# The start of an input projection: three weight chunks' low parts on GpSimd, and the first tile's turn taken in halves

**Trace summary.** One profiled execution on the slowest core, in us unless ns is written; L12 is line 12 of the kernel. 1 busy time (PEld: TensorE's weight loads), 2 busy tenths in 40 slices (PEclk: granted clock), 3 DMA queues, 4 the chain that ended last, 5 costly groups with the idle time before them and its releaser, 6 DMA issues. The chain is left out here.

```text
span 1290.8 us, 21839 instructions
## 1 busy us (share of the span) xinstructions
PE 1172.9 (91%) x7334; PEld 1053.8 (82%) x7334; DVE 900.6 (70%) x1440; ACT 701.9 (54%) x1318; POOL 387.4 (30%) x451
## 2 busy tenths in 40 slices
PE   5999998899999999989999926999999999999960
PEld 4999997688888888877888716999999999999960
DVE  7655543588878778775455784777777777777757
ACT  4222223576777677672223234677766766777636
POOL 1322210247440000003234142333444343334327
PEclk9999999999999999989999957999999999999995
DMA  8244476832321013038554716888888988878748
GB/s 306 85 163 162 145 256 200 266 135 73 113 65 50 8 34 122 14 104 235 187 166 161 251 77 214 274 272 254 288 273 270 276 284 279 269 254 281 215 125 329
DMA packets 161590, 243.06 MB, mean 188 GB/s; under 512 B 13280, under 2 KB 123456, under 8 KB 161536
## 3 DMA queue, kind: packets, MB, share of 16 engines
q1 hardware_dynamic: 151456, 206.97, 48.0%
q0 software_dynamic: 10080, 35.40, 10.1%
HBM read 180.16 MB, written 62.18 MB: 188 GB/s over the span
## 5 line engine op out<-in xcount | busy, mean ns | idle before, releaser
L2315 PE MATMUL ps_gate_up<-xT_hi_lo,w_hi 128*128 128x384 f32 x889 | 259.2, 355 | 0.0
L2316 PE MATMUL ps_gate_up<-xT_hi_lo,w_lo 128*128 128x192 f32 x889 | 222.7, 251 | 0.0
L2316 PEld LDWEIGHTS ps_gate_up<-xT_hi_lo,w_lo 128*128 128x128 f32 x889 | 169.4, 191 | 0.6
L2315 PEld LDWEIGHTS ps_gate_up<-xT_hi_lo,w_hi 128*128 128x128 f32 x889 | 167.3, 188 | 0.7
L2226 DVE TENSOR_TENSOR w_lo<-w_raw,w_hi 128x2048 fp32r<-128x2048 f32 x63 | 143.9, 2284 | 0.0
L999 DVE TENSOR_REDUCE neg_max<-ps_scores 128x1 f32<-128x1024 f32 (+1 forms) x80 | 97.7, 1222 | 49.0 <-PE ps_scores L76 48.9
L913 ACT ACTIVATE probs<-ps_scores,neg_max 128x512 f32<-128x512 f32 x160 | 109.1, 697 | 20.4 <-DVE neg_max L999 17.4
L2057 POOL TENSOR_TENSOR d_wait_carrier<-d_zero 128x1 f32<-128x1 f32 x79 | 35.9, 454 | 275.6 <-PE ps_xT L2305 143.8
L2165 ACT ACTIVATE w_hi<-w_raw 128x2048 fp32r<-128x2048 f32 x62 | 118.3, 1909 | 0.0
L901 ACT ACTIVATE pT_hi<-ps_probsT 128x512 fp32r<-128x512 f32 x160 | 88.1, 598 | 53.3 <-PE ps_probsT L1130 51.7
L1007 DVE TENSOR_TENSOR pT_lo<-ps_probsT,pT_hi 128x512 fp32r<-128x512 f32 x160 | 102.2, 679 | 2.8 <-ACT pT_hi L901 2.6
(11 more groups left out here) (323 smaller groups left out, 3256.1 us busy)
## 6 DMA issues: line engine op xcount, KB each, us to landing
w_raw<-in_w_down SPq DMA_DIRECT2D x32, 1024.0 KB, 6.3
hen_windows_then_w_o_raw<-in_w_gate SPq DMA_DIRECT2D x16, 1024.0 KB, 5.3
hen_windows_then_w_o_raw<-in_w_up SPq DMA_DIRECT2D x16, 1024.0 KB, 5.3
w_raw<-in_w_gate SPq DMA_DIRECT2D x16, 1024.0 KB, 11.5
w_raw<-in_w_up SPq DMA_DIRECT2D x16, 1024.0 KB, 10.3
scratch_x<-x SPq DMA_DIRECT2D x24, 512.0 KB, 2.7
scratch_v<-v_out SPq DMA_DIRECT2D x12, 512.0 KB, 6.1
v_hi_lo<-scratch_v SPq DMA_DIRECT2D x8, 768.0 KB, 4.7
```

The costliest lines, as they stand in the source:

```text
L2315: nc.tensor.matmul(ps[:, 0:2 * N], w_hi[chunk][:, at], xT[:, k, :], start=k == 0, stop=False)
L2316: nc.tensor.matmul(ps[:, 0:N], w_lo[chunk][:, at], xT[:, k, 0:N], start=False, stop=False)
```

**Timings so far.**

| | before |
|---|---|
| median of 3 | 1294.82 us (1294.02 to 1297.4) |
| profiled execution's own time, and its span | 1292.65 us, span 1290.8 us |
| busy share of TensorE / VectorE / ScalarE / GpSimd | 91% / 70% / 54% / 30% |
| 0 to 10 us: TensorE / VectorE / ScalarE / GpSimd busy, DMA share | 0.00 / 3.61 / 1.28 / 1.86 us, 0.72 |
| 10 to 18 us | 3.31 / 7.83 / 5.73 / 1.61 us, 1.02 |
| 18 to 21 us | 3.00 / 3.00 / 2.68 / 0.00 us, 1.02 |
| 21 to 29.1 us | 6.99 / 7.60 / 3.17 / 0.00 us, 1.00 |
| 29.1 to 35 us | 5.87 / 4.79 / 0.85 / 4.46 us, 0.41 |

**Computes.**

```python
x = _layer_norm(x, ln_in_g, ln_in_b)            # before the layer, rows of 1024
...
proj = jnp.einsum('bsd,df->bsf', x, w_in)       # w_in: 1024 x 1184
# 1184 columns = 512 pooled inputs | 384 query latents | 256 key-value latents | 32 rope
pool_out = _pool_mixer(proj[..., :o1], w_pool, pool_scale)
attn_out = _mla(proj[..., o1:o2], proj[..., o2:o3], proj[..., o3:], q_norm_g, w_uq, kv_norm_g, w_ukv)
mix = jnp.einsum('bsm,md->bsd', jnp.concatenate([pool_out, attn_out], axis=-1), w_o)
x = _layer_norm(DEEPNORM_ALPHA * x + mix, ln1_g, ln1_b)
x = _layer_norm(DEEPNORM_ALPHA * x + _expert_choice_ffn(x, w_router, w_gate, w_up, w_down), ln2_g, ln2_b)
```

**Change tried.**

- The low parts of chunks 2, 4 and 6 of `w_in` are taken by GpSimd, counted by a semaphore of their own; the others stay on VectorE. Whoever needs a chunk's low part (TensorE, and SyncE before it loads over the raw buffer) waits on the one that makes it.
- VectorE takes the first tile's rest by halves, with the rests of chunks 0 and 1, ahead of the second tile's `centre_first`; the rest of chunk 3 now stands between `centre_first` and `finish_first` of the second tile.
- ScalarE rounds the first half of the first tile ahead of chunk 0, and the second tile after chunk 6.
- TensorE begins the latents of tile 0 with the first half, and transposes the second tile after four of the eight chunks.
- SyncE issues chunks 5 and 6 one place earlier, ahead of its wait for the centred tile and the load of the tile that follows.

```diff
@@ -147,9 +147,18 @@
 
         N_BLOCKS = N_TILES // 2
         PAIRS = N_BLOCKS // 2
-        X0T_AFTER = (0, 3)
+        RESTS_ON_POOL = (2, 4, 6)
+        RESTS_ON_VECTOR = tuple(c for c in range(KD + KVT_) if c not in RESTS_ON_POOL)
+        TURN_SECOND_AFTER = 3
         SPLIT = Q_RANK
         LAST = N_BLOCKS - 1
+
+        def wait_w_lo(eng, c):
+
+            if c in RESTS_ON_POOL:
+                eng.wait_ge(w_lo_by_pool, RESTS_ON_POOL.index(c) + 1)
+            else:
+                eng.wait_ge(w_lo_done, RESTS_ON_VECTOR.index(c) + 1)
 
         v_rows = late.last_v_rows = [f32(v_out[:, s, :, :, :].rearrange("p h a v -> p (h a v)")) for s in range(2)]
         late.done_with = [x.num for x in m.sems]
@@ -164,7 +173,7 @@
 
             def load_w(c):
                 if c >= RING:
-                    sp.wait_ge(w_lo_done, c - RING + 1)
+                    wait_w_lo(sp, c - RING)
                 if c < KD:
                     sp.dma_start(w_raw[:, c % RING, :], dram["w_in"][c * P:(c + 1) * P, :]).then_inc(w_loaded[c % RING], 16)
                 else:
@@ -178,9 +187,9 @@
             for c in range(RING):
                 load_w(c)
             for s in range(2):
+                load_w(RING + s)
                 sp.wait_ge(x_centred, s + 1)
                 load_x(dram["x_sample"][(2 + s) * P:(3 + s) * P, :], s)
-                load_w(RING + s)
             load_w(RING + 2)
             sp.dma_start(rope_cos[:, :, :], dram["rope_cos"]).then_inc(consts_loaded, 16)
             sp.dma_start(rope_sin[:, :, :], dram["rope_sin"]).then_inc(consts_loaded, 16)
@@ -277,6 +286,9 @@
             pool.wait_ge(filled, 4)
             for s in range(2):
                 reciprocal_std(0, s)
+            for c in RESTS_ON_POOL:
+                pool.wait_ge(w_hi_done, c + 1)
+                pool.tensor_tensor(w_lo[:, c, :], w_raw[:, c % RING, :], f32(w_hi[:, c, :]), ALU.subtract).then_inc(w_lo_by_pool, 1)
             pool.wait_ge(ln_loaded, 16)
             reciprocal_std(1, 0)
 
@@ -301,8 +313,8 @@
 
         @block.scalar
         def _(act):
-            def round_x0T(j, s, slot):
-                for h in range(2):
+            def round_x0T(j, s, slot, halves=range(2)):
+                for h in halves:
                     act.wait_ge(tr_done, 2 * (2 * j + s) + h + 1)
                     act.activation(x0T_hi[slot][:, 4 * h:4 * h + 4, s * P:(s + 1) * P],
                                    ps_tr[h][:, :].rearrange("p (k t) -> p k t", t=P), ACT.Copy).then_inc(tr_hi_done, 1)
@@ -314,10 +326,13 @@
                 else:
                     act.activation(wv_hi[:, c - KD, :], w_raw[:, c % RING, 0:512], ACT.Copy).then_inc(w_hi_done, 1)
 
-            for c in range(KD):
+            round_x0T(0, 0, 0, range(1))
+            round_w(0)
+            round_x0T(0, 0, 0, range(1, 2))
+            for c in range(1, KD - 1):
                 round_w(c)
-                if c in X0T_AFTER:
-                    round_x0T(0, X0T_AFTER.index(c), 0)
+            round_x0T(0, 1, 0)
+            round_w(KD - 1)
 
             def square(j, s):
                 act.wait_ge(lat_done, 2 * (2 * j + s) + 1)
@@ -408,8 +423,8 @@
                 dve.wait_ge(x_centred, 2 * j + s + 1)
                 nc.vector.tensor_tensor(x0[:, s, :], x0[:, s, :], ln_g[:, :], ALU.mult).then_inc(x_scaled, 1)
 
-            def rest_x0T(j, s, slot):
-                for h in range(2):
+            def rest_x0T(j, s, slot, halves=range(2)):
+                for h in halves:
                     dve.wait_ge(tr_hi_done, 2 * (2 * j + s) + h + 1)
                     hi = x0T_hi[slot][:, 4 * h:4 * h + 4, s * P:(s + 1) * P]
                     nc.vector.tensor_tensor(x0T_lo[slot][:, 4 * h:4 * h + 4, s * P:(s + 1) * P],
@@ -487,14 +502,16 @@
             dve.wait_ge(ln_loaded, 16)
             finish_first(0)
             statistics(0, 1)
+            rest_x0T(0, 0, 0, range(1))
+            rest_w(0)
+            rest_x0T(0, 0, 0, range(1, 2))
+            rest_w(1)
             centre_first(1)
-            rest_w(0)
+            rest_w(3)
             finish_first(1)
-            rest_x0T(0, 0, 0)
-            for c in range(1, KD):
-                rest_w(c)
-                if c == X0T_AFTER[1]:
-                    rest_x0T(0, 1, 0)
+            rest_w(5)
+            rest_x0T(0, 1, 0)
+            rest_w(7)
             statistics(1, 0)
             normalise(1, 0)
             dve.wait_ge(consts_loaded, 64)
@@ -562,19 +579,24 @@
 
             def latents(j, s, slot):
                 t = 2 * j + s
-                pe.wait_ge(tr_lo_done, 4 * j + 2 * s + 2)
+                first = isinstance(t, int) and t == 0
+                pe.wait_ge(tr_lo_done, 1 if first else 4 * j + 2 * s + 2)
 
                 pe.wait_ge(lat_scaled, 4 * t)
                 pe.wait_ge(kr_products, 2 * t)
                 halves = ((POOL_DIM, POOL_DIM + SPLIT), (POOL_DIM + SPLIT, IN_DIM))
-                if t == 0:
+                if first:
                     for k in range(KD):
-                        pe.wait_ge(w_lo_done, k + 1)
+                        if k == KD // 2:
+                            pe.wait_ge(tr_lo_done, 2)
+                        wait_w_lo(pe, k)
                         for h, (c0, c1) in enumerate(halves):
                             last = three_passes(nc, ps_lat[h][:, 0:c1 - c0], x0T_hi[slot][:, k, 0:P], x0T_lo[slot][:, k, 0:P],
                                                 w_hi[:, k, c0:c1], w_lo[:, k, c0:c1], k == 0, k == KD - 1)
                             if k == KD - 1:
                                 last.then_inc(lat_done, 1)
+                        if k == TURN_SECOND_AFTER:
+                            transpose_x0(0, 1)
                     return
                 for h, (c0, c1) in enumerate(halves):
                     for k in range(KD):
@@ -612,7 +634,7 @@
 
             def values(j, s, bank):
                 if isinstance(j, int) or s == 0:
-                    pe.wait_ge(w_lo_done, KD + KVT_)
+                    wait_w_lo(pe, KD + KVT_ - 1)
                 pe.wait_ge(kv_lo_done, 2 * j + s + 1)
                 if not (isinstance(j, int) and j == LAST):
                     pe.wait_ge(u_copied, 2 * j + s + 1)
@@ -621,9 +643,7 @@
                                         wv_hi[:, k, :], wv_lo[:, k, :], k == 0, k == KVT_ - 1)
                 last.then_inc(v_done, 1)
 
-            for s in range(2):
-                transpose_x0(0, s)
-
+            transpose_x0(0, 0)
             latents(0, 0, 0)
 
             def step(i, last=False):
```

More of the change, by code:

```diff
@@ L130, in phase_project @@
         w_loaded = [m.sem(f"a_w_loaded{s}") for s in range(RING)]
-        w_hi_done, w_lo_done = m.sem("a_w_hi_done"), m.sem("a_w_lo_done")
+        w_hi_done, w_lo_done, w_lo_by_pool = m.sem("a_w_hi_done"), m.sem("a_w_lo_done"), m.sem("a_w_lo_by_pool")
         stats_part, stats_done = m.sem("a_stats_part"), m.sem("a_stats_done")
```

**Effect.** About level: a run takes 0.34% more time than it did.

The change makes the kernel slower: 1297.8 us median of 15 runs (1295.44 to 1301.58) against 1293.84 us of 15 runs before (1291.55 to 1299.19). The ratio is 1.0034 with a 95% interval of 1.0023 to 1.0044, or 4.4 us (3.0 to 5.7).

A forecast was written before the change was run, and what follows sets the result against it. Arrival of the weights, through chunk 7's rounding and rest, bounds TensorE at the projection's begin. Some 4 us lost between GpSimd and VectorE, plus the order, make about 5 us: 1299.5 us predicted, range 1294.5 to 1303.

The forecast's parts named there:

- TensorE cannot pass the last chunk of weights: At the projection's begin: an earlier first half starts TensorE sooner, but bytes ahead of chunk 7 stay the same; no change.
- the exclusion adds some 8.3 us: GpSimd's three rests, about 2.76 us each, exclude VectorE where both read two operands from SBUF; 8.3 us added.
- 4.2 us of work leave VectorE: Three weight rests at 1.39 us each move from VectorE to GpSimd, taking 4.2 us from VectorE.
- the order adds about 1 us more: The new queue order adds more to some 4 us lost by GpSimd and VectorE, making about 5 us.
- near 33 us: End of chunk 7's rest, laid out one after another: near 33 us instead of 28.0, all on the path.
- That chain: Second tile's centring and finish (1.3 us each) precede TensorE's transposes of it; ScalarE rounds chunk 7 only after that turn.
- chunk 7's load: The load of the last weight chunk waits for GpSimd's chunk 2; part of the order's added delay, no separate size.
- The way to the other side: GpSimd's rests slip in beside VectorE's PSUM-reading work, chunk 7 lands sooner, start gains about 2 us: 1293 us.

**Why the forecast was right.**

The forecast was 1299.5 us in a range of 1294.5 to 1303, slower with a chance of 0.58. Measured were 1297.8 us, a ratio of 1.0034 (1.0023 to 1.0044), or 4.4 us where about 5 had been forecast. That the kernel is slower is clear of the noise. That it is slower by over 0.3%, the outcome that got the 0.58, is not, as the interval lies on both sides of that line; there the forecast had some luck.

**The main cause.** While GpSimd runs one of its three subtractions of 128x1184, which read two operands from SBUF, a VectorE instruction with two SBUF operands does not get on. In the kernel after, three such instructions took 3.75, 3.88 and 3.72 us instead of 1.28, 1.39 and 1.28. With the new orders kept and GpSimd made to subtract three times for nobody, the same stretching came back (2.47, 2.49 and 2.45 us) and the kernel took 1302.51 us against 1293.39 us for the kernel before, measured beside it: 9.2 us more, with no work taken from VectorE and no one waiting for GpSimd. With the new orders and all rests on VectorE it took 1295.19 against 1294.78 us, 1.4 us more by the ratio. The 7.8 us between the two are the price of three subtractions on GpSimd, close to the 7.4 us of stretching. With GpSimd filling the same tiles with zeros, so that it wrote and did not read, VectorE's instructions beside it took 1.28 and 1.38 us. That kernel still took 1296.44 against 1294.78 us, 2.1 us more by the ratio, so the fills show what stretches VectorE and not that the time comes back. A slow GpSimd is not the cause either: in both traces of the changed kernel TensorE waited 0.53 us for a low part that GpSimd made. No run has a GpSimd instruction that reads a single SBUF operand.

The Trainium skill, "SBUF — State Buffer", section "Who interferes with whom", says that a VectorE instruction with two SBUF inputs contends with a GpSimd instruction that reads SBUF and not with one that only writes it. The traces agree: 3.7 to 3.9 us beside reads, 1.28 to 1.38 us beside writes. The same section of the Trainium skill calls the port pair that the two share an exclusive lock, and says that the order of issue decides who blocks. Here too the traces agree: VectorE was held where GpSimd had begun first, and where VectorE had begun first, with GpSimd's rests in the old orders, one GpSimd subtraction took 3.64 us against 2.71.

**What could not be gained.** The forecast said that TensorE cannot pass the last chunk of weights, so that beginning earlier gains nothing. With the new orders and all rests on VectorE TensorE began the latents at 15.23 us instead of 18.25 us, then waited 1.54 us for chunk 7 instead of 0.70, and began the pooled inputs at 29.70 instead of 29.10 us. The step held.

**The balance.** The forecast said that the exclusion adds some 8.3 us, that 4.2 us of work leave VectorE, and that the order adds about 1 us more. Measured in a second trace of the changed kernel, in which the input bias came in time: 2.47 + 2.48 + 2.49 = 7.4 us of stretching, against three rests saved at 1.3 us each, 3.9 us. That leaves 3.5 us, and chunk 7's low part was done 3.7 us later than before (31.69 against 28.01 us), where the forecast had it near 33 us. So the 8.3 us were a little large, as GpSimd's instruction held VectorE for 2.5 us and not for the 2.76 us that had been estimated by columns.

**The part of the order.** The forecast laid the second tile's centring and finish into the same queue and made its turn and ScalarE's rounding of chunk 7 wait for them. That chain is there: in the changed kernel ScalarE rounded chunk 7 directly behind the second tile in both traces. Alone it costs little: with the new orders and all rests on VectorE, the pooled inputs began 0.6 us later, and the time rose by 1.4 us with an interval from -0.4 to 3.1. The forecast's 1 us lies in it, but no run tells it from nothing. GpSimd's rests in the old orders cost 2.6 us (1.0 to 4.1); added up, the two give 4.0 us, beside the 4.4 us of the whole change.

**A step that did not bind.** The forecast also named chunk 7's load, which waits for GpSimd's rest of chunk 2. That load was issued at 20.79 us in the changed kernel's second trace, but ScalarE was busy with the second tile until 28.5 us and took chunk 7 without a wait for the DMA. The load was late and cost nothing.

**The way to the other side.** The forecast's best case was that GpSimd's rests slip in beside VectorE's PSUM-reading work and the start gains 2 us. It did not happen in the changed kernel: in both its traces VectorE's PSUM-reading rests (0.68 us each) lie in other stretches than GpSimd's subtractions, and each of the three subtractions met an instruction with two SBUF operands. With GpSimd's rests in the old orders one PSUM-reading rest did run beside a subtraction and was not stretched (1.28 us for two), but the instruction behind it was.

**What stays rough.** The kernel before itself spreads over 7.6 us (1291.55 to 1299.19), so a cost of 4.4 us is read from medians and from the stage, not from one span. The first trace of the changed kernel is 7.6 us longer than before's, of which 2 us are an input bias that landed late (VectorE could use it at 11.1 us; at 8.8 to 9.6 us in the traces of the six other runs, one of them the same kernel). The second trace is 9.8 us longer in its span, and 6 of these us lie behind the stage that was changed, unexplained.

**What to carry to other kernels.**

Before work is moved from VectorE to GpSimd, look at the operands on both sides: where both read two operands from SBUF, the two engines take turns, and the price is nearly GpSimd's whole instruction (2.5 of its 2.71 us here) against the shorter one saved on VectorE (1.3 us). In these runs a VectorE instruction with one of its operands in PSUM ran beside a GpSimd subtraction unstretched (seen once), and so did VectorE instructions with two SBUF operands beside GpSimd fills that only write. A short look at one pair of overlapping instructions in the old trace, one of them much longer than its twin elsewhere, was enough here to see this coming.

**What the runs showed beyond that.**

**The engines alternate.** VectorE's ready instructions did not go through in a row while a subtraction waited. In both traces of the changed kernel a first subtraction went through, then the VectorE instruction that it had held, then the second subtraction, then the next VectorE instruction (3.75, then 3.87 us, back to back, in the second trace). So both of these subtractions were paid nearly in full.

**GpSimd's length in the profile includes its wait.** The same subtraction is recorded at 2.71, 3.28, 3.56 and 3.64 us, the longer ones where a VectorE instruction with two SBUF operands was under way at its start. By these rows GpSimd takes 2.71 / 1.39 = 1.95 times VectorE's time for this shape. The Trainium skill, "GPSIMD Engine Reference", section "3.1 Elementwise — side-by-side cycle accounting", gives a ratio of 1.96 for an fp32 addition of 2048 columns, with which these rows agree.

**Behind the waits TensorE ran at a lower clock.** The busy time of the engines by stretch (stretch in us, length, PE, PEld, DVE, ACT and POOL busy with instructions, granted clock of TensorE, DMA share, GB/s), first of the kernel before, then of the one with GpSimd's rests in the old orders:

```profile
28.00:32.00 4.00, 3.93 (x31) 3.94 (x32) 2.92 (x7) 1.06 (x4) 2.07 (x4) 1.00 0.47 190
```

```profile
28.00:32.00 4.00, 2.61 (x10) 2.58 (x10) 3.96 (x5) 0.00 (x0) 1.36 (x1) 0.68 0.80 298
```

In the second TensorE had waited 1.73 and 0.38 us for chunks that VectorE made late and 1.39 us for GpSimd's, and the granted clock then fell: from 30 to 32 us it was 0.50, which is the lower of its two levels, 1.2 GHz. The last two chunks took 3.49 us (29.42 to 32.91) where one took 1.03 us before (28.07 to 29.10), some 1.4 us more for the two. So a late operand there cost its wait and a slower clock behind it. In the changed kernel's second trace the clock was 0.50 from 23 to 29 us, towards the end of a wait of 3.69 us and behind it, but back at 1.00 from 30 us on; TensorE then waited for chunk 7's low part all the same (0.19 us), so there the lower clock did not reach the end of the stage.
